# Building attention bias tables in a ConvFFN stage instead of an even mixer stage

### What does this kernel compute?

```python
for layer in range(DEPTH):                      # DEPTH = 2
    h = rmsnorm(x, norm_pre_mix[layer])
    if layer % 2 == 0:
        y, ... = even_mixer(h, ...)             # gated linear attention | Conformer convolution
    else:
        y, ... = odd_mixer(h, ...)              # dilated window attention with T5 bias | gMLP
    x = x + rmsnorm(y, norm_post_mix[layer])
    h = rmsnorm(x, norm_pre_ffn[layer])
    f, fb = conv_ffn(h, ffn_buf[layer], ...)    # (gelu(g) * val) @ w_down, D_FF = 2816
    x = x + rmsnorm(f, norm_post_ffn[layer])

# in dilated_attn, for the patterns (128, 1), (512, 4), (2048, 16)
bias = rel_bias[t5_bucket(dilation * jnp.arange(J)), g * C_HEADS:(g + 1) * C_HEADS]
s = einsum(q, k) + bias
p = exp(s - lse)
```

### Which lines change?

The calls that build the tables on TensorE, ScalarE and VectorE leave the even stage of P1. TensorE's now stands in the first ConvFFN stage of P1, after the first half of the down projection; ScalarE's stands between its third and fourth output chunk; VectorE's stands after its norm of the next stage's input. The transfers of SyncE that fetch the shifted rows stay where they are.

```diff
+TABLES_IN = ("P", 1, "ffn", 0)
@@ pe_even
         pe.e.matmul(ps[:, 0:T], lhsT=N.ones_bf[:], rhs=B.sqo[:], start=True, stop=True).then_inc(*up(key))
-    if (kind, g) == ("P", 1):
-        pe_tables(N, pe)
     pe_ahead(N, pe, place)
@@ act_even
-    if (kind, g) == ("P", 1):
-        act_tables(N, act)
     act_ahead(N, act, place)
     act_ahead_root(N, act, place)
@@ dve_even
     taps.emit(dve, 124)
-    if (kind, g) == ("P", 1):
-        dve_tables(N, dve)
     dve_ahead(N, dve, place)
@@ pe_between_down
     if kb == 1:
         pe_ahead(N, pe, place)
+    if kb == 2 and place == TABLES_IN:
+        pe_tables(N, pe)
@@ act_ffn
     for o in range(8):
+        if o == 3 and place == TABLES_IN:
+            act_tables(N, act)
         act_y(N, act, place, "pe_ffn", o)
@@ dve_ffn
     dve_ahead(N, dve, place)
+    if place == TABLES_IN:
+        dve_tables(N, dve)
     if before_s_ffn(place):
```

### What does the profiler show before the change?

How to read it: one execution, slowest core, us unless ns; L and a number is a source line. 1 busy time by engine, 2 the same in 40 slices (tenths; PEclk the granted TensorE clock), 3 DMA queues, 4 the chain that set the end, 5 groups by cost and what they waited for, 6 DMA issues and landing times.

```text
span 2752.1 us, 41838 instructions; the slowest of 8 cores (2726.8 to 2752.1 us)
## 1 busy us (share of the span) xinstructions
PE 2077.8 (75%) x12969; PEld 1104.0 (40%) x12969; DVE 1608.0 (58%) x2809; ACT 1361.1 (49%) x2713; POOL 501.1 (18%) x888
## 2 busy tenths in 40 slices
PE   3858739999788998985944299978686255599985
PEld 2323304444444444342413044445454154544444
DVE  1674926685446957465864875956535221285954
ACT  2454526675345767345443285745344121175843
POOL 3000001222000312010000031321101054431322
PEclk9968859999888999997967599999897555599997
DMA  9999863799952556483564156656768676656776
GB/s 151 174 142 148 133 76 123 164 201 194 169 118 87 189 171 218 150 197 77 138 116 141 58 198 207 223 189 245 150 173 165 176 283 249 246 201 204 235 206 217
DMA packets 134387, 474.76 MB, mean 173 GB/s; under 512 B 15795, under 2 KB 77533, under 8 KB 102787
## 3 DMA queue, kind: packets, MB, share of 16 engines
q1 hardware_dynamic: 68123, 314.74, 36.1%
q0 software_dynamic: 63024, 151.83, 31.6%
q10 hardware_dynamic: 3024, 5.51, 0.7%
HBM read 501.31 MB, written 156.33 MB: 239 GB/s over the span
## 4 chain that ended last, share of the span: by engine, by line
PE 41%; DVE 18%; DMA 17%; issue 11%; SPq 5%; ACT 4%; POOL 2%; another core or an unknown queue 1%; DVEq 1%; ACTq 0%; POOLq 0%
PE ps L1139 15%; PE ps L1797 10%; DVE ffn_P_c0t L1943 5%; DMA od_S_cst<-c 5%; DMA wslot<-wsc 4%; PE ps L1157 4%; PE ps L1404 2%; DVE ffn_P_act L1952 2%; DMA tile<-xp 2%; DVE yT_P L1094 2%; DMA wsc<-w_in_even 2%; PE ps L1003 1%; PE ps L1297 1%; PE ps L2148 1%; DMA y_p<-tile 1%
## 5 line engine op out<-in xcount | busy, mean ns | idle before, releaser
L1139 PE MATMUL ps<-hT,wslot 128*128 128x512 bf16 (+1 forms) x4760 | 916.6, 355 | 98.4 <-DMA wslot<-wsc 42.0
L1139 PEld LDWEIGHTS ps<-hT,wslot 128*128 128x128 bf16 x4760 | 441.4, 101 | 561.2 <-issue 125.9
L1906 ACT ACTIVATE ffn_P_c0t<-ps,ffnp 128x512 f32<-128x512 f32 x352 | 278.4, 791 | 89.3 <-DVE ffn_P_act L1952 89.3
L1797 PE MATMUL ps<-ffn_P_act,wslot 128*128 128x512 bf16 x1408 | 315.6, 380 | 0.2
L1946 DVE SCALAR_TENSOR_TENSOR ffn_P_c0t<-ffn_P_up,ffnp,ffn_P_c0t 128x512 f32<-128x512 f32 x352 | 264.4, 751 | 37.7 <-DVE ffn_P_c0t L1943 1.4
L1943 DVE SCALAR_TENSOR_TENSOR ffn_P_c0t<-ffn_P_up,ffnp,ffn_P_c0t 128x512 f32<-128x512 f32 x352 | 262.3, 745 | 6.0 <-ACT ffn_P_c0t L1906 5.1
L1094 DVE TENSOR_TENSOR yT_P<-yT_P,rstd_post 128x512 f32<-128x512 f32 x128 | 86.4, 686 | 304.5 <-ACT rstd_post L1044 304.5
L1582 DVE SCALAR_TENSOR_TENSOR ev_P_cc<-ev_P_ub,cbp,ev_P_cc 128x512 f32<-128x512 f32 x360 | 246.4, 743 | 0.5
L1903 ACT COPY ffn_P_up<-ps 128x512 f32<-128x512 f32 x352 | 207.1, 588 | 8.7 <-PE ps L1139 8.6
L1797 PEld LDWEIGHTS ps<-ffn_P_act,wslot 128*128 128x128 bf16 x1408 | 137.7, 98 | 167.0 <-issue 4.9
L1754 POOL COPY ffn_P_up<-hal 128x4 f32<-128x4 f32 x176 | 88.2, 501 | 519.2 <-ACT sq L1171 361.0
(11 more groups left out here) (339 smaller groups left out, 2932.7 us busy)
## 6 DMA issues: line engine op xcount, KB each, us to landing
wslot<-wsc SPq DMA_DIRECT2D x205, 1024.0 KB, 7.7
s_kv<-c POOLq DMA_DIRECT2D x128, 510.0 KB, 9.4
od_S_cst<-c SPq DMA_DIRECT2D x16, 2048.0 KB, 8.7
wsc<-w_up POOLq DMA_DIRECT2D x20, 1024.0 KB, 126.5
od_S_cst<-c SPq DMA_DIRECT2D x16, 1024.0 KB, 9.6
s_kv<-c POOLq DMA_DIRECT2D x32, 504.0 KB, 9.5
wslot<-wsc SPq DMA_DIRECT2D x20, 768.0 KB, 9.0
wslot<-wsc SPq DMA_DIRECT2D x25, 512.0 KB, 5.8
```

What stands on the lines that cost most here:

```text
L1139: mm = pe.e.matmul(ps[0:M, 0:T], lhsT=w[:, k, col0:col0 + M], rhs=N.hT[:, k, 0:T], start=(k == 0), stop=(k == 7))
L1797: mm = pe.e.matmul(N.down[o][:, 0:T], lhsT=w[:, j - k0, oc * 128:(oc + 1) * 128], rhs=B.act[:, j, :], start=(j == 0), stop=(j == 21))
L1906: act.e.activation(out=cd, in_=psv, func=AF.Identity, bias=N.ffnp[:, ch, prow + 3:prow + 4], scale=N.ffnp[:, ch, prow + 2:prow + 3]).then_inc(
```

### What were the times without the change?

| what | value |
|---|---|
| median of 3 runs | 2822.39 us (2756.61 to 2984.0) |
| the profiled execution | 2753.68 us, span 2752.1 us on the slowest core |
| spans of the 8 cores | 2726.8 to 2752.1 us |
| TensorE busy | 2077.8 us (75%) |
| VectorE busy | 1608.0 us (58%) |
| ScalarE busy | 1361.1 us (49%) |
| chain that ended last | PE 41%, DVE 18%, DMA 17%, issue 11% |
| stretch 328 to 394 us | TensorE busy 23.23 of 66 us, granted clock 0.55, DMA share 0.89 |
| stretch 660 to 680 us | TensorE busy 20.00 of 20 us, granted clock 1.00, DMA share 1.03 |
| stretch 560 to 640 us | TensorE busy 74.08 of 80 us, DMA share 1.03 |

### What happened to the run time?

Change in run time: -1.2%.

The changed kernel took 2726.63 us (median of 5 runs, 2723.01 us the lowest) against 2756.61 us before: 30.0 us less, a ratio of 0.9879 with a 95% interval of 0.9855 to 0.9902. That is faster, clear of the measurement's uncertainty, and inside the 2% band. In some executions the four cores of one die ran at a lower clock: the ratios leave these out, the experiments that had many of them are given by ratio and lowest time, and where a profiled execution was one, its rows are taken from the other die's cores.

The account below looks back on a forecast made before the run. The prediction took the even stage's long stop for table work and its transfers as the bound: -59 + 13.3 + 12 = -34 us from the measured execution of 2753.7 us gives 2720 us, range 2700 to 2760 us.

Parts of the forecast that it names:

- The 59 us: P1's even stage: without the table block, squares start at 333.4 us, layer norm copies wait for VectorE's taps; tail 59 us earlier.
- 13.3 us of table work in a full stage: First ConvFFN's down projection of P1: twelve tables 10.3 us, two small transposes about 3 us, all on TensorE's path.
- A new stall of 12 us: P0's first up projection: third and fourth weight blocks, issued at 378 us behind table transfers, land near 396, wanted near 384.
- Slower by pure addition: First two ConvFFN stages: saturated transfers and casts eat the shift; 13.3 us of table work plus bank waits remain, about 2772 us.

### Why was the prediction right, and which term was too small?

The forecast was 2720 us in a range of 2700 to 2760 us, from three terms: the tail of P1's even stage 59 us earlier, 13.3 us of table work in the down projection, and a new stall of 12 us. Measured were 2726.63 us, 30.0 us less than 2756.61 us. The kind of each term was right. The stall was sized too small, and a gain that nobody had forecast made up for half of that.

**The main cause.** In the kernel before, P1's even stage was held up for about 60 us by the transfers of the bias tables, which SyncE issues one behind the other: from 332.81 us, the start of ScalarE's last root, to 392.99 us, when the next stage's squares began. TensorE's last wait for such a transfer alone was 20.09 us. With the table work moved to the down projection of P1's first ConvFFN stage, the squares begin at 333.51 us and the next stage's up projection starts 59.5 us earlier, in the mean of the cores. That the stop was waiting and not work was shown by leaving the table work where it was and making the transfers plain (2 KB rows of another tensor, the tables' values left out): the stop fell from 59.8 to 15.3 us on core 2 and the kernel took 2712.60 us, less than the changed kernel.

**The 59 us: right in size, one reason wrong.** The layer norm copies start 59.3 us earlier on the core that was read. The prediction had VectorE's taps of the convolution hold them up. They did not: the first copy starts with no idle time behind ScalarE's root of the next norm, at 339.88 us as at 399.20 us before, while the last taps still run (to 340.39 us). Both chains end at about the same time, so this step cost nothing by luck.

**13.3 us of table work in a full stage: right.** The products and transposes take 13.0 us of TensorE on the core that was read, with one wait of 0.52 us. The parts differ from the prediction's: the two small transposes took 1.6 us and not 3 us (that was read where they ran at a lower clock), the tables 11.4 us with the wait and not 10.3 us. In the mean of the cores the down projection grew by 14.7 us, since on six of the eight cores the granted clock fell for some microseconds towards the end of the fp32 products (0.60 from 626 to 632 us on core 2), which the sum did not have. With the nine products of the reversed identity issued twice, the way from P0's down projection to the odd stage grew by 7.1 us for 7.7 us of passes, so the work is on the path and not hidden behind waits for weights.

**A gain that was not forecast.** With the move itself the way from P0's down projection to the odd stage grew by only 10.0 us. P0's down projection became 5.1 us shorter (45.9 to 40.7 us): on core 7 a wait of 2.28 us for the squares of the next norm was gone from it, and eight products took 1.89 us and not 4.02 us. Why the squares are ready in time now was not tried.

**A new stall of 12 us: right in kind, too small.** This is the term that was off. The prediction had the third and fourth weight block of the up projection issued at 378 us behind the table transfers and landed near 396 us, 18 us later, with TensorE in want of them at 384 us. TensorE went on when the fourth block had landed, at 406.0 us in the mean of the cores. About 7 us of these 10 us are SyncE's: the third block was asked for at 378.9 us as forecast, but its load held the queue for 2.4 to 7.4 us, and the fourth was asked for at 384.9 us. The other 3 us are the landing, 21.1 us and not 18 us, with the DMA engines 0.93 and 0.94 busy on the two cores that were read. The stall was 17.7 to 28.6 us by core, 21.0 us in the mean.

**The sum.** At the odd stage of P0 the shift was 27.3 us and not 34 us: the stall and the stage around it took 10 us more than forecast and the table work 1.4 us more, and the gain in P0's down projection gave 5.1 us back. The spans shrank by 26.2 us in the mean of the cores and by 29.4 us on the slowest, so about 3 us of the measured 30.0 us lie in how the cores happened to spread. That the forecast came within 7 us of the measured time owes something to luck: the unforeseen gain and the spread both made up for a part of the missing stall.

**Why it is a matter of order.** With the six transfers of the last table taken from SyncE and issued by GpSimd, SyncE asked for the next block at 363 us and not at 376 us (core 2), the waits in that up projection fell from 22.2 us to 9.8 us on the same four cores, and the ratio from 0.9879 to 0.9826. What is left of them came almost wholly one pair of blocks later: that load was asked for as soon as its slot was free and took 22.5 to 25.1 us to land, while the DMA engines were fully busy. Which transfers made it slow was not tried.

**Slower by pure addition: did not happen.** The prediction's strongest way to a slower kernel, the shift eaten by the busy DMA engines of the first ConvFFN stages, was real for 21 us of 59.5 us and not for the rest.

**What the change really buys.** With plain transfers the moved and the unmoved kernel were the same (ratios 0.9832 and 0.9824, odd stage of P0 at 636.0 and 635.0 us on the same cores). So the move is a way to hide slow transfers, at a price of about 15 us of work in a full stage where it had mostly been waiting time before. The plain transfers leave the tables' values out, so they show a bound and not a kernel to use. The Trainium skill, in DMA: Bandwidth & Descriptors, Rules for kernel authors, says that a strided last dimension lowers to one descriptor per element. The last table's last transfer is of this kind: four single elements of 4 bytes for each of the 128 partitions, 640 elements apart. It moves 2 KB in all and held SyncE's queue for 10.07 us on core 7, so its bytes do not explain its cost. How many descriptors it became no run here shows.

### What carries over to other kernels?

When work is moved away from a wait, look at whose queue the waited for transfers stand in, and at what stands behind them: once the wait is gone, the next user of that queue (here the weight loads of the next stage) is wanted earlier and becomes the wait. Move or split the transfers together with the work, and look at how long the other queue takes to land them: GpSimd's took 150 us for transfers that SyncE landed in 29 us or less. And ask first whether the transfers themselves can be made quick: here that alone, with the tables' values left out, gave as much as the move and its repair together (ratios 0.9824 and 0.9826).

### What did the runs show of the hardware?

The time that a transfer holds SyncE's queue did not go by its bytes. Four 256 KB table transfers with four runs of 512 bytes per partition took 5.8 to 10.3 us each from a source with a step of 1024 elements (the changed kernel, core 7; the first line below); the same 256 KB in runs of 2 KB had a median of 0.68 us (the kernel before with plain transfers, core 2; the last line). Shape alone does not settle it either. The four table transfers ahead of those have the same size and the same runs, and the first of them took 0.71 us, the slowest 8.02 us (second line). And the small transfers of the last table, at 4.1 to 11.8 us on SyncE (third line), held GpSimd for 0.75 us each in the run where it issued them (fourth line, core 2), though they then took 150 us to land:

```profile
L578 SPq DMA_DIRECT2D tp<-LD x4: 5841/7703/10323, 293.3 to 314.6; - x4
L574 SPq DMA_DIRECT2D tp<-LU x4: 712/4008/8023, 276.3 to 286.1; - x4
L589 SPq DMA_DIRECT2D tp<-LD x4: 4084/6364/11792, 340.0 to 363.5; - x4
```

```profile
L591 POOL DMA_DIRECT2D tp<-LD x4: 749/757/767, 247.6 to 267.0; - x4
```

```profile
L576 SPq DMA_DIRECT2D tp<-norm_pre_mix x9: 446/676/3703, 276.5 to 293.0; - x9
```

The columns are duration in ns, least, median and greatest, then the first and the last start in us. Whether the hold is the making of the transfer's parts or a wait for room behind earlier transfers was not told apart. That transfers early in the row were quick speaks for the second having a share.

In the run with plain transfers the time to landing did not follow: the plain transfers took 36.6 us in the median, no less than the scattered ones of before (28.8 us in the median, core 2). They stopped nobody, because they were asked for by 294.7 us and TensorE came to them at 334 us. It was the issue and not the landing that decided.

The granted clock of TensorE fell to its lower level (1.2 and not 2.4 GHz) for a few microseconds in two places that bear on the sum: at the end of the fp32 products in the changed kernel's down projection, where it was 0.60 from 626 to 632 us on core 2, and in the kernel before, behind the wait of 2.28 us in P0's down projection, where it was 0.83 from 520 to 530 us (core 7). In the changed kernel, without that wait, the same eight products took 1.89 us in place of 4.02 us.
